# Rounded parts in the memory projections, a reordered SSM stage, and SWA sample rows in four column tiles

**Profiler page.** The page is one execution under the profiler, slowest core; times in us unless marked ns, Lnnn a source line. Parts: engine busy times, 40 slices in busy tenths (PEclk is TensorE's granted clock), DMA queues, the critical chain, the costliest instruction groups (busy, mean ns, idle before and its releaser), DMA issues.

```text
span 2402.1 us, 33014 instructions
## 1 busy us (share of the span) xinstructions
PE 2121.3 (88%) x14008; PEld 1847.4 (77%) x14008; DVE 838.2 (35%) x1628; ACT 612.4 (25%) x1091; POOL 162.1 (7%) x198
## 2 busy tenths in 40 slices
PE   4746599988989999997999999968798889999998
PEld 3545478764879999996888887754575569999998
DVE  3796722233142224223221105742313333222422
ACT  3323113132043333111121103422123213333311
POOL 0233100001000000000002100033000100000000
PEclk9878799998989999998999999988999899999999
DMA  5521324415133332220112220059420523333221
GB/s 133 156 55 28 54 75 146 152 35 211 53 88 87 87 87 90 73 84 18 53 61 72 88 76 19 1 169 277 139 82 18 211 88 83 86 85 89 80 79 62
DMA packets 219648, 217.93 MB, mean 91 GB/s; under 512 B 16968, under 2 KB 202900, under 8 KB 217492
## 3 DMA queue, kind: packets, MB, share of 16 engines
q1 hardware_dynamic: 201284, 142.61, 20.9%
q0 software_dynamic: 17120, 70.13, 8.6%
q10 hardware_dynamic: 1136, 3.64, 0.4%
HBM read 200.33 MB, written 11.83 MB: 88 GB/s over the span
## 4 chain that ended last, share of the span: by engine, by line
PE 66%; DMA 4%; DVE 3%; ACT 1%; POOL 1%; issue 0%; ACTq 0%; DVEq 0%; POOLq 0%; SPq 0%
PE ps L1993 14%; PE ps L1403 11%; PE ps L1404 11%; PE ps L1405 11%; PE ps L1224 6%; PE ps L1600 3%; PE ps L2139 2%; DMA arena<-in_cache_swa_k_dram 2%; PE ps L2124 1%; DMA arena<-in_cache_swa_v_dram 1%; DMA arena<-in_cache_mem_v_dram 1%; PE ps L2114 1%; PE ps L1616 1%; PE ps L1649 1%; PE ps L2328 1%; PE ps L2128 1%
## 5 line engine op out<-in xcount | busy, mean ns | idle before, releaser
L1403 PE MATMUL ps<-h_hi_r,w_parts_r 128*128 128x272 f32 x1664 | 483.9, 291 | 19.1 <-DVE h_lo_r L1282 19.1
L1405 PE MATMUL ps<-h_hi_r,w_parts_r 128*128 128x272 f32 x1664 | 480.6, 289 | 0.0
L1404 PE MATMUL ps<-h_lo_r,w_parts_r 128*128 128x272 f32 x1408 | 407.9, 290 | 0.0
L1993 PE MATMUL ps<-ring,hT 128*128 128x256 f32 (+1 forms) x1440 | 337.4, 395 | 5.1 <-DVE hT L1291 5.1
L1403 PEld LDWEIGHTS ps<-h_hi_r,w_parts_r 128*128 128x128 f32 x1664 | 316.0, 190 | 23.9 <-issue 16.6
L1993 PEld LDWEIGHTS ps<-ring,hT 128*128 128x128 f32 (+1 forms) x1440 | 290.9, 262 | 46.7 <-issue 12.5
L1405 PEld LDWEIGHTS ps<-h_hi_r,w_parts_r 128*128 128x128 f32 x1664 | 317.0, 191 | 0.0
L1404 PEld LDWEIGHTS ps<-h_lo_r,w_parts_r 128*128 128x128 f32 x1408 | 268.7, 191 | 0.0
L1391 ACT ACTIVATE w_parts_r<-ring 128x2048 fp32r<-128x2048 f32 (+1 forms) x76 | 128.6, 1692 | 396.1 <-PE ps L1405 396.1
L1224 PE MATMUL ps<-hT,ring 128*128 128x272 f32 x896 | 211.1, 399 | 2.7 <-ACT hT L906 1.1
L1397 DVE TENSOR_TENSOR w_parts_r<-ring,w_parts_r 128x2048 fp32r<-128x2048 f32 (+1 forms) x76 | 152.9, 2012 | 168.7 <-ACT w_parts_r L1391 168.5
(11 more groups left out here) (353 smaller groups left out, 2672.8 us busy)
## 6 DMA issues: line engine op xcount, KB each, us to landing
ring<-in_ffn_w_in_dram SPq DMA_DIRECT2D x88, 512.0 KB, 4.7
ring<-in_ffn_w_out_dram SPq DMA_DIRECT2D x16, 1408.0 KB, 6.3
ring<-in_attn_w_qkv_dram SPq DMA_DIRECT2D x18, 1024.0 KB, 5.1
ring<-in_mem_w_kv_dram SPq DMA_DIRECT2D x16, 1024.0 KB, 5.9
arena<-in_cache_mem_k_dram POOLq DMA_DIRECT2D x16, 1024.0 KB, 7.5
arena<-in_cache_mem_v_dram POOLq DMA_DIRECT2D x16, 1024.0 KB, 6.5
ring<-in_mem_w_q_dram SPq DMA_DIRECT2D x8, 1024.0 KB, 5.3
ring<-in_mem_w_o_dram SPq DMA_DIRECT2D x8, 1024.0 KB, 5.2
```

Of the source, the lines that this page charges most:

```text
L1403: t.matmul(out, w[0][:, k, cs], xhi, start=start, stop=False)
L1404: t.matmul(out, w[0][:, k, cs], xlo, start=False, stop=False)
L1405: return t.matmul(out, w[1][:, k, cs], xhi, start=False, stop=stop)
L1993: ins = t.matmul(b[0:rows(tt), 256 * c:256 * c + 256], hT[:, k, sl], w[:, k, :], start=(k == 0), stop=(k == KT - 1))
```

**Old kernel.**

| | us |
|---|---|
| median of 3 runs | 2407.05 (2404.06 to 2414.92) |
| profiled execution | 2403.92 |
| its span | 2402.1 |
| PE busy | 2121.3 (88%) |
| DVE busy | 838.2 (35%) |
| ACT busy | 612.4 (25%) |
| POOL busy | 162.1 (7%) |

**Reference program.**

```python
def trunk(x, mem_k, mem_v, ...):
    for i in range(2):
        h = rms_norm(x, norm_mix_g[i])
        if i == 0:                                   # S5 state-space layer, GELU, GLU
            hr, hi = scan(a, einsum(ug, bbar))       # complex, diagonal, 64 groups of 16
            y = einsum(hr, c_re) - einsum(hi, c_im) + d_skip * u
            g = gelu(y); y = g * sigmoid(g @ w_glu + b_glu)
        else:                                        # sliding windows, 3 groups of 8 heads of 64
            q, k, v = split(h @ w_qkv)               # 1024 -> 9 * 512
            y = merge(softmax(rms(q) @ rms(k)) @ v) @ w_o
        x = x + y
        h = rms_norm(x, norm_mem_g[i])
        q = rms_norm((h @ w_q).reshape(.., 4, 256), q_g)
        x = x + (softmax(q @ mk / 16) @ mv) @ w_o    # 256 memory rows, 4 heads of 256
        x = x + (silu(h2 @ w_in[:, :FF]) * (h2 @ w_in[:, FF:])) @ w_out
```

**Modification.** Three edits. First, the query and output projections of memory attention use rounded parts and `mm3`, with weights stationary and rows moving; the queries so come out already transposed, their squared lengths are summed by a product with ones, and raw weights are split by ACT and DVE (`a_wsplit`, `v_wsplit`). The attention's output is written as its two parts `xhi` and `hhi`. Two of the four cache slots serve as weight parts until the last query product. Second, the SSM stage is reordered: PE, ACT and DVE take up the next batch's U, Q, W and K around the current batch's Y; there are two buffers for the turned input, and POOL makes the skip term. Third, the 32 sample rows of a SWA unit are products into four column tiles (feature tile k into tile k mod 4), copied by ACT, and summed by one product with the matrix `sel`.

```diff
+        for name in "UQWK":
+            plan_four(name, 0)
         for k in range(NB):
...
+            if k + 1 < NB:
+                plan_four("U", k + 1)
+                plan_four("Q", k + 1)
+            plan_four("Y", k, (0, 1))
+            if k + 1 < NB:
+                plan_four("W", k + 1)
+            plan_four("Y", k, (2, 3))
+            if k + 1 < NB:
+                plan_four("K", k + 1)
...
+        def pool_skip(L, k):
+            if k == 0:
+                L.need("ss8_ready", 1)
+                landed(L.e, ("par", 1))
+            else:
+                landed(L.e, ("K", k - 1, 3))
...
             for k in range(NB):
                 pool_qb(L, k)
+                pool_skip(L, k)
...
+            a_q(L, 0)
+            a_taps(L, 0)
+            a_norm8(L, 1)
             for k in range(NB):
-                a_batch(L, k)
+                if k + 1 < NB:
+                    a_q(L, k + 1)
+                a_gelu(L, k)
+                if k + 1 < NB:
+                    a_taps(L, k + 1)
+                a_yT(L, k)
+                if k + 2 < NB:
+                    a_norm8(L, k + 2)
...
+            v_rotations(L)
+            for k in range(NB):
+                v_turned(L, k)
+                v_ca(L, k)
+                v_states(L, k)
...
+            pe_uq(pe, 0)
+            pe_w(pe, 0)
+            pe_k(pe, 0)
             for k in range(NB):
-                pe_batch(pe, k)
+                if k + 1 < NB:
+                    pe_uq(pe, k + 1)
+                pe_y(pe, k, 0)
+                if k + 1 < NB:
+                    pe_w(pe, k + 1)
+                pe_y(pe, k, 1)
+                if k + 1 < NB:
+                    pe_k(pe, k + 1)
+                pe_yT(pe, k)
```

```diff
             for h in range(MH):
-                w = uslot(("mq", l, h), KT)
-                for i in range(3):
+                w = pe_wready(pe, l, h)
+                for i in range(4):
+                    if i == 2 and h >= 1:
+                        lengths(h - 1)
                     b = fill(pe, ("mq", l, h, i))
...
+                    for k in range(KT):
+                        if (h, i) == (0, 0):
+                            pe.wait_ge(S("h_lo"), KT * 2 * l + k + 1)
+                        ins = mm3(b[:, 0:HT], w, k, slice(P * (i // 2), P * (i // 2) + P), hhi[:, k, half(i % 2)],
+                                  hlo[:, k, half(i % 2)], k == 0, k == KT - 1)
                     filled(("mq", l, h, i), ins)
...
+        def a_wsplit(L, l, n):
+
+            q = 2 * MH * l + n
+            uready(L.e, ("mq", l, n) if n < MH else (f"mo{l}", n - MH, 0))
+            if n % MH >= 2:
+                mw_used(L.e, l, n - 2)
+            elif n >= MH:
+                full(L, ("ssT", l, DB - 1))
+            nc.scalar.activation(mw_part(n, 0), mw_raw(l, n), ACT.Copy).then_inc(S(f"mw_hi{q % 2}"), 1)
+
+        def v_wsplit(L, l, n):
+
+            q = 2 * MH * l + n
+            L.e.wait_ge(S(f"mw_hi{q % 2}"), q // 2 + 1)
+            nc.vector.tensor_tensor(mw_part(n, 1), mw_raw(l, n), mw_part(n, 0).bitcast(F32), ALU.subtract) \
+              .then_inc(S(f"mw_split{q % 2}"), 1)
...
+                elif n == 2:
+                    mw_used(sp, l, MH - 1)
...
             def finish(g):
-                b = full(L, ("mo", l, g, 0))
-                free(L, ("mo", l, g, 0), v.tensor_copy(hT[:, 2 * g, 0:SEQ], b[:, :]))
+                for d in range(2):
+                    L.need("x_hi", 9 * l + 2 * g + d + 1)
+                    b = full(L, ("mo", l, g, d))
+                    free(L, ("mo", l, g, d), v.tensor_tensor(hhi[:, 2 * g + d, 0:SEQ], b[:, :],
+                                                             xhi[:, 2 * g + d, 0:SEQ].bitcast(F32), ALU.subtract))
...
             a_memkv(L, 1)
+            a_wsplit(L, 0, 0)
             a_norm(L, 0)
...
-            v_norm(L, 0, lambda m: g_mem(0, m))
+            v_wsplit(L, 0, 0)
+            v_norm_split(L, 0, lambda m: g_mem(0, m))
```

```diff
+                b = fill(pe, ("qkv", u, "parts"))
+                uready(pe, ("qkv", u))
+                for k in range(KT):
+                    if u == 0:
+                        pe.wait_ge(S("h_ready"), k + 1)
+                    j = k % 4
+                    ins = t.matmul(b[NS * j:NS * j + NS, 0:RUNIT], hT[:, k, SEQ:], w[:, k, :], start=(k < 4),
+                                   stop=(k >= 4))
+                filled(("qkv", u, "parts"), ins)
+                for i in range(2):
...
+                landed(pe, ("qkv", u, "parts"))
+                if u == 0:
+                    pe.wait_ge(S("sel_ready"), 1)
+                b = fill(pe, ("qkv", u, 2))
+                filled(("qkv", u, 2), t.matmul(b[0:NS, 0:RUNIT], sel, scr[:], start=True, stop=True))
```

More of the change, by code:

```diff
@@ L266, in plan_memattn @@
             item("soT", l)
-            plan_resid(f"mo{l}")
+            for j in range(4):
+                unit(f"mo{l}", j, 0)
+                projection_ends(l, MH + j)
+                for m in range(2):
+                    for h in range(2):
+                        item(f"mo{l}", 2 * j + m, h)
         def plan_ffn(l):
@@ L285, in plan_swa @@
                 unit("qkv", u)
+                item("qkv", u, "parts")
                 for i in range(3):
@@ L1055, in pe_batch, with pe_yT @@
+        def pe_yT(pe, k):
+            t = nc.tensor
             for i in range(4):
@@ L1438, in pe_ffn, with a_round @@
                     ins.then_inc(S("half_used"), 1)
+        def a_round(L, n):
+            for m in range(KT):
+                L.need("hs_ready", KT * n + m + 1)
+                L.did(nc.scalar.activation(hhi[:, m], sq[:, m], ACT.Copy), "h_hi")
         def a_ffn(L, l):
@@ L1690, in pe_memattn @@
                     landed(pe, ("mo", l, g, d))
-            pe_resid(pe, f"mo{l}", KT, hT)
+            for j in range(4):
+                w = pe_wready(pe, l, MH + j)
+                for m in range(2):
+                    for h in range(2):
+                        key = (f"mo{l}", 2 * j + m, h)
+                        b = fill(pe, key)
+                        for k in range(KT):
+                            ins = mm3(b[:, 0:HT], w, k, slice(P * m, P * m + P), xhi[:, k, half(h)], hhi[:, k, half(h)],
+                                      k == 0, k == KT - 1)
+                        filled(key, ins)
@@ L1693, in a_memattn, with root @@
         def a_memattn(L, l):
             s = nc.scalar
-            L.need("qs_init", l + 1)
+            def root(h):
+                for i in range(2):
+                    b = full(L, ("mn", l, h, i))
+                    if MH * l + h > 0:
+                        L.need("qn_ready", MH * l + h)
+                    free(L, ("mn", l, h, i), s.activation(rstd[:, half(i)], b[:, 0:HT], ACT.Sqrt, bias=epst[:],
+                                                          scale=1.0 / MD))
+            a_round(L, 2 * l)
@@ L1718, in a_memattn @@
-            b = full(L, ("mqT", l, MH - 1, 1))
-            free(L, ("mqT", l, MH - 1, 1), s.activation(qT[:, 2 * MH - 1, 0:SEQ], b[:, :], ACT.Copy, scale=g_mq(l, 1)))
+                    d, hf = i // 2, half(i % 2)
+                    if h >= 2 and i == 0:
+                        landed(L.e, ("mn", l, h - 2, 1))
+                    L.did(s.activation(sqb[:, h % 2, d, hf], b[:, 0:HT], ACT.Square), "q_sq")
+                    free(L, ("mq", l, h, i), s.activation(qT[:, 2 * h + d, hf], b[:, 0:HT], ACT.Copy, scale=g_mq(l, d)))
@@ L1721, in turned_weights @@
+                if h + 2 < MH:
+                    a_wsplit(L, l, h + 2)
+            root(MH - 1)
             def turned_weights(g):
@@ L2020, in a_qkv @@
                     dst = Vt[:, :, g, RUNIT * hh:RUNIT * hh + RUNIT]
+                b = full(L, ("qkv", u, "parts"))
+                free(L, ("qkv", u, "parts"), s.activation(scr[:], b[:, 0:RUNIT], ACT.Copy))
                 for i in range(3):
```

333 lines of the change are left out of this document (173 added, 160 removed).

**Predicted.** TensorE was taken as the bound, busy 88% of the span, with waits for VectorE in SSM batches and norms. Savings of 42 + 32 + 21 = 95 us from 2403.92 gave 2308.9, stated as 2310, range 2283 to 2345.

**Effect.** Run time went down by 3.2%.

The changed kernel takes 2331.29 us, median of four runs (2322.10 to 2334.37), against 2405.56 for the kernel before on the same chip: ratio 0.968, 95% interval 0.964 to 0.972. It is 74 us faster. The forecast was 2310 with a range of 2283 to 2345, so the time lies in the range, but a fifth of the expected gain is missing: between the profiled executions 70.1 us (2403.92 to 2333.83) where the sum said 95.

What follows compares the result with a forecast made beforehand.

Steps and rivals of the forecast that it cites:

- main case: Whole kernel: the time comes out as summed, 2310 us within 12 us or so; chance 0.58.
- rival 3: SSM stage: VectorE's states wait for TensorE before K, each batch 36 us or more, saving 10 or less; 2325; chance 0.15.
- step 4: Memory attention: output halves pass ACT then DVE, so the last head's weights wait behind a second half; 1.8 us lost a layer.
- Rounded projections: Memory projections: three rounded records replace a plain product; query stage 58.0 us from 75.2 and 74.7, output stage 50.8 from 61.7.
- Starts behind a split: Memory query projection: the first weight split delays its start, losing 4.8 us in layer 0 and 2.8 in layer 1.
- Tail after the last query product: Memory attention, last query product to first transposed weights: 15.3 us instead of 18.05, saving about 3 a layer.
- Transfers: Memory attention: raw output weight units 2 and 3 now load just before the last cached value blocks; 3.5 us lost a layer.
- SWA tiles: SWA projections: sample rows in four column tiles take 1.65 us instead of 3.57, saving 1.9 a unit, 32 us in all.
- rival 1: SWA projections: the column tiles don't run together, each unit costs 0.6 us more; time 2353; chance 0.05.
- SSM: SSM stage pipelined: Y of batch 0 to Y of batch 3 in 95.5 us against 117.8, less 0.8 for transfers; saves 21.
- rival 2: SSM stage: POOL's tables meet little of VectorE's CA tables, saving 33 to 38 us; time 2295; chance 0.2.
- Full exclusion by the Trainium skill: SSM stage: DVE pays for the whole exclusion with POOL, CA takes 23.4 us, the part saves 12; time 2319.

Runs made afterwards that it cites:

- e1: Changed kernel with VectorE's subtraction of head h-2 in memory attention moved behind the turned weights of head h-1; 2318.3 us, ratio 0.963.
- e4: Changed kernel with the third and fourth weight units of the memory output projection loaded only after the last cached value block landed; one run, 2317.3 us.
- e8: Changed kernel with all eight sample-row products of a SWA unit summed in the first column tile instead of four; one run, 2371.2 us.
- e3: Changed kernel with POOL making the Q/B tables for batch 0 alone, later batches reusing them, so part of the computation is left out; 2295.9 us.

**Why the prediction was right, and where it was off.**

The range held, and each part had the right sign. The mechanisms were right but for one step (4), and the main case, 2310 within 12 us, was missed: the time is 21 above it. It lies where the range had been left open for rival 3 and for unseen waits. Rival 3 isn't in the trace; step 4 and losses in untouched stages filled that room, so that the range held is in part luck. The steps:

1. **Rounded projections.** Forecast 58.0 us for the query stage, measured 58.9 and 58.4; 50.8 for the output stage, measured 51.0 and 50.0. Right.
2. **Starts behind a split.** Idle ahead of the first product forecast near 10 and 8 us. The distance from the norm's products to the first query product is 10.8 (6.2 before) and 8.7 (6.3): 4.6 and 2.4 lost, forecast 4.8 and 2.8. Right.
3. **Tail after the last query product.** Forecast 15.3, measured 15.4 twice. Right.
4. **"The last head's weights stand behind a second half: 1.8 a layer".** This is the step that failed. I had seen the order (both halves pass ACT and then DVE) and priced it once, for the last head. It stands in every head: the subtraction on VectorE waits for ACT's copies, and the next head's weights are queued behind it. From the first turned weights to the first turned key block the stage went from 29.7 to 35.6 us in layer 0 and from 28.0 to 38.1 in layer 1: 16 us where I had 3.6. e1 gives 13 of them back. Another 1.4 a layer stands behind it, before the first sample scores, and stays in e1. The rest of the 16 lies in layer 1, whose first 10 us of this part have a clock of 0.71 (window, length, busy time per engine, clock), where the kernel before had 1.00; TensorE now idles 7.78 us ahead of it, for 2.62 before:

```profile
1759.00:1769.00 10.00, 9.82 (x29) 6.98 (x30) 3.10 (x7) 3.61 (x11) 0.00 (x0) 0.71 0.00 0
```

5. **Transfers, 3.5 a layer.** The last block lands in 12.9 and 13.3 us instead of 9.99. The stage of the sample values grew by 2.5 and 3.4 us (20.3 and 18.0 before), and e4 takes 2.6 and 2.8 back. Right, a little high. The 2.4 us that e4 gains in the output projection of layer 0 are no part of this loss: the kernel before started it at the lower clock too, and the forecast had left its 2.8 us in.
6. **SWA tiles, 32.** 34.1 by stages, 31.8 between medians. e8 shows the tiles at 1.00 us, the value of the earlier trace rows. Right; rival 1 is out.
7. **SSM, 21.** 19.6 by stages, 20.0 between medians; over all traces the old order takes 117.3 to 120.1 us and the new one, with POOL as in the change, 96.4 to 98.5. The CA tables took 17.8, 18.7 and 9.1 us, forecast 16 to 19 twice and 9 once. The chain that I summed was right, and e3 gives the bound that I had without a meeting. One term was too low: CA(1), from 171.30 us on, met nearly all of POOL's work (168.59 to 187.10), not two thirds. The batches take 35.9, 37.0 and 26.6 us by the ends of VectorE's states, where I had 33, 36 and 26.5. By the starts of Y it is 37.8, 37.2 and 23.3, for TensorE, turning the next tables first, starts Y of batches 1 and 2 some 3 us after their states. For rival 2 the tables would have had to miss POOL; they didn't. Rival 3, VectorE waiting for K, isn't in the trace.
8. **Full exclusion by the Trainium skill** (SBUF — State Buffer, Who interferes with whom) would have made CA 23.4 us; the trace has 18.7. The measurement decides: a meeting, not a sum of both.
9. **Not forecast:** the sample window attention, 6.8 us, open; GLU and SWA prompt attention, 6.2 us, a clock that varies between executions; 1.2 from Y of batch 3 to the GLU, of which the kernel before shows 0.9 in its second profile.

By profiles: 95 forecast; 12.4 missing in part 1 and 1.4 in part 3, 2.1 more in part 2, 14.1 lost in point 9, and 1.0 back in small stages. That leaves 70.2; the two executions are 70.1 apart.

**What to carry to other kernels.**

When a result must now pass two engines, look at what is queued behind the second engine's instruction in every turn of the loop, not at the end alone: here one subtraction, placed one step too early in VectorE's queue, ate 13 of the 55 us that the faster products gave, and moving it cost nothing. Price it by the loop's period, against the busy time of the engine that should set it. A transfer that comes free earlier will be issued earlier; ask which late-needed load may wait for an urgent one. And where VectorE and GpSimd must work at once, put GpSimd beside instructions that read PSUM.

**What the runs showed of the hardware.**

- Beside GpSimd, VectorE products with two SBUF inputs of 512 columns, five or six in a row, took 1.47 to 1.59 us instead of 0.73, those of 256 columns with one input from PSUM 0.45 as ever; POOL's own went from 1.11 to between 1.43 and 1.90 us. Both pay, yet less than if each waited for the whole of the other.
- Four column tiles of plain fp32, 32 stationary columns, 256 moving: 16 records in 1.00 us against 3.57 in one tile, 3.6 times as fast, without a visible price for the change of tiling.
- The same instruction stream without gaps took 58.7 or 61.7 us (GLU) from one trace to the next, at a granted clock of 1.00 or 0.95. A difference of 3 us in one stage of one profile is no evidence for an edit.
- Two 1 MB weight loads of one queue beside the last cached values of another stretched the last of these from 10.5 to 13 us (e4 against the changed kernel).
